# Block-diagonal 64-column operands in the triangular inverses, and two element-wise steps moved into the input projections

### What is the reference?

```
# even mixer                                       h: (tokens, 1024)
cols = h @ w_in;  g_cols, r_cols = split(cols)     # GLA | RWKV, 14 tiles of 128 features
prev = concat([s_shift, r_cols[:-1]])              # each sample: its stored row
xr = r_cols + (prev - r_cols) * mu                 # token shift
new_shift = r_cols[-1]
# RWKV, per head:  S = S diag(w) + (S (-kk)) (kk*a)^T + v k^T ;  y = S r   (token by token)
# odd mixer
sq, sk, sv, dqkv, dz, da, db = split(h @ w_in)
y[t] = silu(sum_i dqkv[t - 3 + i] * dn_conv[i])    # i = 0..3, 1536 channels, rows before t=0 from s_conv
A = tril(beta * (k k^T) * decay, -1);  tv, tk = solve(I + A, ...)   # delta rule, by chunks
```

### What was edited?

1. **`unit_inverses`.** In the merges the four quarters become two halves of 64 rows. The stationary operand is 64x64 with the two 32x32 blocks of a half on its diagonal and zeros beside them: `ltd` from `lt` (POOL clears and fills it), `xd` from X (ACT writes it in two copies of all 128 partitions, each scaled by a column of 0 and 1 from the constants). The moving operand keeps 32 columns. Only U comes from TensorE; V is made by DVE's 32x32 block transpose after the masked copy. TensorE's first transposes and ACT's copies of them go. `wide` shares the room of `ltd`. The tail is the same.
2. **Token shift.** It leaves `gla_states` for the even projection, tile by tile: ACT writes mu times the previous column (and the samples' rows) and the last rows, DVE adds (1 - mu) times the tile in one instruction, two tiles behind each level's keys. SP loads `state_shift` in `start`, and stores the last rows at the head of `gla_states`.
3. **Convolution.** It leaves `stick_prompt` for the odd projection, whose weights are put in a new order (`ODD_ORDER`), so that the 12 tiles come first. DVE's sums of tile `a` stand in `beside[a + 1]`; those of tile 0 wait for POOL, and POOL for `state_conv`, which SP loads after the first tile is scaled. POOL keeps the last rows tile by tile, ACT applies Silu two tiles later, SP stores the rows in the same stage.

The core of the diff:

```diff
+ODD_ORDER = [*range(DQ, DZ), *range(SQ, DQ), *range(DZ, ODD_TILES)]
...
@@ start, gla_pool, gla_scalar @@
+                sp.dma_start(self.shift_parts()[0], self.d["state_shift"]).then_inc(self.shift_loaded.sem, 16)
                 self.feed(sp, following.at + SLOTS)
+        self.shift_prepared(pool)
+            for k in (2 * i, 2 * i + 1):
+                self.shift_shares(act, leg, k)
+    def keys_and_shift(self, dve, i):
+        self.gla_keys(dve, i)
+        for k in (2 * i, 2 * i + 1):
+            self.shift_tile(dve, k)
+    def shift_prepared(self, pool):
+        nc, (_, _, stay, mixed) = self.nc, self.shift_parts()
+        for m in mixed:
+            nc.gpsimd.memset(m[:, 0:1], 0.0)
+        nc.gpsimd.tensor_scalar(stay, self.param("mu"), -1.0, 1.0, ALU.mult, ALU.add).then_inc(self.shift_cleared.sem, 1)
+    def shift_shares(self, act, leg, k):
...
+        nc.scalar.activation(m[:, 1:T], x[:, 0:T - 1], ACT.Copy, scale=mu)
+        nc.scalar.activation(m[:, T:N], before[:, j], ACT.Copy, scale=mu)
+        nc.scalar.activation(last[:, j], x[:, T - 1:N], ACT.Copy).then_inc(self.shift_ready.sem, 1)
+    def shift_tile(self, dve, k):
...
+        nc.vector.scalar_tensor_tensor(x, x, stay[:, j:j + 1], mixed[k % 2], ALU.mult, ALU.add).then_inc(self.shift_done.sem, 1)
...
@@ unit_inverses: tensor @@
                         if n == 0:
-                            pe.wait_ge(*after(self.scalar_out, 1, g))
+                            pe.wait_ge(*after(self.pool_out, 1, g))
                         for h in range(8):
-                            for q in quarters:
-                                ins = nc.tensor.matmul(narrow(g, q)[:, h], lt[g][q, h, q], uv[g][q, 1, h], start=True, stop=True)
+                            for half in (lower, upper):
+                                ins = nc.tensor.matmul(narrow(g, half)[:, h], ltd[g][half, h], uv[g][half, 1, h], start=True, stop=True)
...
                         for h in range(8):
-                            for q in quarters:
-                                nc.tensor.matmul(both(g, q)[:, 0, h], xs[g][q, h], uv[g][q, 0, h], start=True, stop=True)
-                        for h in range(8):
-                            for q in quarters:
-                                ins = nc.tensor.matmul(both(g, q)[:, 1, h], uv[g][q, 0, h], xs[g][q, h], start=True, stop=True)
+                            for half in (lower, upper):
+                                ins = nc.tensor.matmul(narrow(g, half, 1)[:, h], xd[g][half, h], uv[g][half, 0, h], start=True, stop=True)
@@ unit_inverses: scalar, vector, gpsimd @@
+                        for x in range(2):
+                            ins = nc.scalar.activation(xd[g][:, :, quarters[x]], narrow(g), ACT.Copy,
+                                                       scale=self.cst[:, EVEN_BLOCKS_AT + x:EVEN_BLOCKS_AT + x + 1])
-                        self.dve.tell(nc.vector.copy_predicated(uv[g], merge.unsqueeze(2).to_broadcast([P, 2, 8, BLOCK]), both(g)),
-                                      self.vector_out)
+                        self.dve.step(nc.vector.copy_predicated(uv[g][:, 0], merge, narrow(g, bank=1)))
+                        transposed(g)
+                def transposed(g):
+                    flat = uvs[:, g]
+                    self.dve.tell(nc.vector.transpose(flat[:, 1], flat[:, 0]), self.vector_out)
+                for g in range(groups):
+                    pool.wait_ge(*after(self.vector_out, 0, g))
+                    for n, q in enumerate(quarters):
+                        ins = nc.gpsimd.tensor_copy(ltd[g][q, :, quarters[n % 2]], lt[g][q, :, q])
...
@@ feed_forward: sync, vector @@
+                    self.feed(sp, legs[3].at + 2 * SLOTS)
+                    self.tile_read(sp, legs[3], 0)
+                    sp.dma_start(earlier, self.d["state_conv"]).then_inc(self.conv_loaded.sem, 16)
+                    self.feed(sp, self.lin["out1"].at + SLOTS)
+                    sp.wait_ge(self.conv_kept.sem, self.conv_kept.at(14))
+                    self.store(sp, self.d["p_conv"], kept)
+                    self.store(sp, self.d["s_conv"], later)
+                    sums = {a + 1: (lambda a=a: self.conv_sums(dve, a)) for a in range(12)}
+                    self.projected(dve, legs[3], next_norm, ODD_ORDER, sums)
+    def conv_rows(self, pool, leg):
+        pool.wait_ge(self.conv_loaded.sem, self.conv_loaded.at(16))
...
+        for a in range(12):
+            self.tile_read(pool, leg, a)
+            nc.gpsimd.tensor_copy(pc[:, a], x[:, a, T - 3:T])
+            nc.gpsimd.tensor_copy(sc[:, a, 2], x[:, a, T:N]).then_inc(self.conv_kept.sem, 1)
+    def conv_scalar(self, act, leg):
+        for a in range(14):
+            if a >= 2:
...
+                self.act.step(nc.scalar.activation(x[:, a - 2], y[:, a % 2], ACT.Silu))
+            if a < 12:
+                self.tile_read(act, leg, a)
+                nc.scalar.activation(y[:, a % 2], x[:, a], ACT.Copy, scale=w[:, 3, a:a + 1]).then_inc(self.conv_scaled.sem, 1)
+    def conv_sums(self, dve, a):
+        if a == 0:
+            dve.wait_ge(self.conv_kept.sem, self.conv_kept.at(2))
...
+            self.dve.step(nc.vector.scalar_tensor_tensor(
+                y[:, a % 2, lag:T], x[:, a, 0:T - lag], w[:, i, a:a + 1], y[:, a % 2, lag:T], ALU.mult, ALU.add))
```

More of the change, by code:

```diff
@@ L87, in constants @@
     for i, n in enumerate(MERGES):
[L88 to L91, removed]
+        at = MERGE_AT + i * BLOCK
+        out[:, at:at + BLOCK] = np.tile(m[f"level{n}"][:BLOCK, :BLOCK], (P // BLOCK, 1))
+    for x in range(2):
+        out[:, EVEN_BLOCKS_AT + x] = np.arange(P) // BLOCK % 2 == x
     out[:, PAIRS_AT:PAIRS_AT + BLOCK] = np.tile(m["level1"][:BLOCK, :BLOCK], (P // BLOCK, 1))
@@ L699, in _ @@
             def _(sp):
-                self.feed(sp, self.lin["out1"].at + SLOTS if not last else down.at + down.units)
-                if last:
+                if not last:
+                    _, _, kept, _, earlier, later, _ = self.conv_parts()
+                    self.feed(sp, legs[3].at + 2 * SLOTS)
[5 more added lines that the diff above has]
+                    self.store(sp, self.d["s_conv"], later)
+                else:
+                    self.feed(sp, down.at + down.units)
                     for o in range(KT):
@@ L918, in shift_parts @@
     def shift_parts(self):
[L921 to L939, removed]
@@ L940, in shift_parts @@
-        return sh, last, r, first, tiles
+        before = self.cut(self.G_SHIFT, R_TILES, B)
+        last = self.cut(self.G_SHIFT + 112, R_TILES, B + 1)
+        stay = self.cut(self.G_SHIFT + 238, R_TILES)
+        mixed = [self.c[:, EVEN_TILES + x] for x in range(2)]
+        return before, last, stay, mixed
+    def shift_prepared(self, pool):
[3 more added lines that the diff above has]
+        nc.gpsimd.tensor_scalar(stay, self.param("mu"), -1.0, 1.0, ALU.mult, ALU.add).then_inc(self.shift_cleared.sem, 1)
@@ L1387, in unit_inverses @@
         xs = [self.cut(x_at + 256 * g, 8, BLOCK) for g in range(groups)]
-        wide = [self.cut(wide_at + 512 * g, 8, 64) for g in range(groups)]
+        ltd, xd = ([self.cut(at + 512 * g, 8, 64) for g in range(groups)] for at in (ltd_at, xd_at))
+        wide = ltd
         quarters = [slice(BLOCK * q, BLOCK * (q + 1)) for q in range(4)]
@@ L1417, in _ @@
                     fill(pe, g, 2 * g)
-                for g in range(groups):
-                    pe.wait_ge(*after(self.vector_out, 1, g))
-                    for h in range(8):
-                        for q in quarters:
-                            ins = nc.tensor.matmul(narrow(g, q)[:, h], uv[g][q, 0, h], self.const("ident")[q, q], start=True, stop=True)
-                    ins.then_inc(self.tensor_out.sem, 1)
                 for n in range(n_merge):
@@ L1448, in _ @@
                 for g in range(groups):
[L1449 removed]
+                    pe.wait_ge(*after(self.scalar_out, 1 + n_merge, g))
                     for h in range(8):
@@ L1469, in _ @@
                     ins.then_inc(self.tensor_out2.sem, 1)
-                self.tensor_out.count += (3 + n_merge + 1) * groups
+                self.tensor_out.count += (1 + n_merge + 2) * groups
                 self.tensor_out2.count += (n_merge + 2) * groups
```

172 lines of the change are left out of this document (80 added, 92 removed).

### Where does the old version spend its time?

One profiled execution on the slowest core, in us unless ns is written; L12 is line 12 of the kernel. 1 busy time (PEld: TensorE's weight loads), 2 busy tenths in 40 slices (PEclk: granted clock), 3 DMA queues, 4 the chain that ended last, 5 costly groups with the idle time before them and its releaser, 6 DMA issues. The chain is left out here.

```text
span 2398.7 us, 47344 instructions
## 1 busy us (share of the span) xinstructions
PE 2081.4 (87%) x21385; PEld 1940.3 (81%) x21385; DVE 1232.2 (51%) x1512; ACT 479.3 (20%) x734; POOL 170.3 (7%) x128
## 2 busy tenths in 40 slices
PE   7996545696998999999999978756589889999999
PEld 6996435686996799999999965446489759999999
DVE  6767461225843455554444448343476336555532
ACT  2111430113204211111000028431321232111100
POOL 2111010101200100000110010001030001000000
PEclk9997665588998999999999989855899999999999
DMA  4221000001438132233222241200034542222321
GB/s 180 82 78 58 17 19 5 3 2 47 131 125 315 54 97 88 88 96 109 86 77 88 96 131 34 79 2 3 40 106 158 192 185 90 88 92 92 108 97 60
DMA packets 52426, 209.61 MB, mean 87 GB/s; under 512 B 6450, under 2 KB 7090, under 8 KB 46258
## 3 DMA queue, kind: packets, MB, share of 16 engines
q1 hardware_dynamic: 52274, 207.37, 25.4%
HBM read 193.94 MB, written 13.40 MB: 86 GB/s over the span
## 5 line engine op out<-in xcount | busy, mean ns | idle before, releaser
L394 PE MATMUL ps<-mx_hi,w_hi 128*128 128x260 f32 x2560 | 518.7, 284 | 15.2 <-DVE w_lo L371 9.9
L394 PE MATMUL ps<-mx_hi,w_lo 128*128 128x260 f32 x2560 | 516.5, 283 | 0.0
L394 PE MATMUL ps<-mx_lo,w_hi 128*128 128x260 f32 x2560 | 515.8, 283 | 0.0
L394 PEld LDWEIGHTS ps<-mx_hi,w_hi 128*128 128x128 f32 x2560 | 395.5, 189 | 19.0 <-DVE w_lo L371 10.1
L394 PEld LDWEIGHTS ps<-mx_hi,w_lo 128*128 128x128 f32 x2560 | 395.5, 189 | 0.0
L394 PEld LDWEIGHTS ps<-mx_lo,w_hi 128*128 128x128 f32 x2560 | 394.4, 189 | 0.0
L369 DVE CAST w_hi<-w 128x1024 fp32r<-128x1024 f32 (+1 forms) x256 | 186.9, 730 | 349.4 <-PE ps L394 342.3
L371 DVE TENSOR_TENSOR w_lo<-w,w_hi 128x1024 fp32r<-128x1024 f32 (+1 forms) x256 | 329.4, 1287 | 8.8
L394 PE MATMUL ps<-hid_hi,w_hi 128*128 128x260 f32 x704 | 141.8, 283 | 0.0
L394 PE MATMUL ps<-hid_hi,w_lo 128*128 128x260 f32 x704 | 141.7, 283 | 0.0
L394 PE MATMUL ps<-hid_lo,w_hi 128*128 128x260 f32 x704 | 141.3, 282 | 0.0
(11 more groups left out here) (479 smaller groups left out, 2909.0 us busy)
## 6 DMA issues: line engine op xcount, KB each, us to landing
w<-in_w_gu SPq DMA_DIRECT2D x88, 512.0 KB, 3.7
w<-in_w_in SPq DMA_DIRECT2D x56, 512.0 KB, 3.7
w<-in_w_down SPq DMA_DIRECT2D x32, 704.0 KB, 4.1
w<-in_w_xkv SPq DMA_DIRECT2D x32, 512.0 KB, 3.6
scr<-in_mem_k SPq DMA_DIRECT2D x10, 1024.0 KB, 9.7
scr<-in_mem_v SPq DMA_DIRECT2D x10, 1024.0 KB, 11.2
w<-in_w_out SPq DMA_DIRECT2D x16, 512.0 KB, 3.7
w<-in_w_xq SPq DMA_DIRECT2D x16, 512.0 KB, 3.7
```

The costliest lines, as they stand in the source:

```text
L394: ins = nc.tensor.matmul(self.ps[:, 2 * (o % 2) + s, 0:b - a], w[:, k, :], v[:, x, a:b], start=first, stop=last)
```

### How long did it take before?

| what | value |
|---|---|
| time, median of 3 runs | 2405.79 us (2405.52 to 2407.76) |
| the profiled execution | 2400.66 us, of which 2398.7 are the span shown |
| PE busy | 2081.4 us, 87% of the span |
| DVE busy | 1232.2 us, 51% |
| ACT busy | 479.3 us, 20% |
| POOL busy | 170.3 us, 7% |
| mean granted TensorE clock | 0.90 of full speed |

### What was predicted before the run?

Bounds were read by stage: TensorE in the odd projection, TensorE's issue stops in the inverses, DVE in GLA states, dependent steps in stick-breaking. Terms -12.4 - 36.5 - 17.2 + 5.1 - 4.5 = -65.5 gave 2340 us, range 2322 to 2362.

### Did it help?

The kernel now needs 3.1% less time.

The changed kernel takes 2330.52 us (median of 4 runs, 2327.47 to 2333.21) beside 2405.65 before: a ratio of 0.9686 (95% interval 0.9669 to 0.9703). The forecast was 2340, 65.5 us less in the profile's terms; it became 75 less by the medians, and 73.2 less from one profiled execution to the other (2400.66 to 2327.47).

A forecast was written before the change was run, and what follows sets the result against it.

The forecast's parts named there:

- The step that priced a pair at 53.4 ns: Inverses' merges: 64x64 load and multiply pairs, two halves at once, cost 53.4 ns each (bounds 27 and 109).
- the bound of 40: RWKV's inverses: forecast -36.5 us, with bounds of -30 to -40.
- Cheap pairs: Rival, inverses: pairs run at 27 ns because the clock rises to 2.4 GHz; 2304 us; chance 0.08.
- 13.6 us without a gap at 0.50: Argument against a higher clock in the inverses: TensorE busy 13.60 of 13.60 us around a 64x64 row, clock staying 0.50.
- Gaps by count: Rival, inverses: the issue gap returns after every 128 pairs whatever their length; +20, 2360 us; chance 0.08.
- DVE as a bound: Rival, odd projection: POOL's copies collide with DVE, passing the tile period by up to 1 us, twelve times; 2352; chance 0.08.
- the halves: Rival, inverses: tiles on the two halves don't overlap, 107 ns a pair; +82, 2422 us, slower; chance 0.04.
- the full gaps: Rival, inverses: the idle 59.8 us belong to the stage and stay; sum -5.8, 2400 us; chance 0.02.
- States stage: GLA states: token shift removed from DVE, -12.4 us; the state sum's 1024 KB store then ends the stage.
- Odd projection: Convolution moved in: +5 us (+2 to +9), 4.4 lost once behind POOL's sums and 0.7 for a clock that may fall.
- Stick-breaking: Convolution moved out: -4.5 us (-1 to -8), from six head periods at 11.2 us, less a clock loss.
- I give 1.7 back: Stick-breaking: 1.7 us taken off the -6.2 gain, since a period with TensorE idle 3.41 us may lower the clock.

The follow-up runs named there:

- Experiment 3: Changed kernel with the merges' products back to 32x32 operands on four quarters, V still from DVE's transposes; 2334.26 us, ratio 0.9708.
- experiment 5: Changed kernel with 32x32 operands on four quarters, V from DVE, each multiplying 64 moving columns instead of 32, heads descending; 2339.74 us, one run.
- experiment 11: Changed kernel with the heads of each product in descending order, all moving operands 32 columns wide; 2325.32 us, one run.
- experiment 12: Changed kernel with heads descending and only the very first product of the first merge 64 columns wide in either inverse, all others 32; 2310.28 us, one run.
- experiment 8: Changed kernel in which the GLA states stage no longer waits for its samples' store to land; 2328.91 us, one run.
- Experiment 7: Changed kernel with stick-breaking's loop reordered: ACT makes the next head's exponential after the first of a head's four weights and copies the output itself; 2319.92 us, ratio 0.9651.

### Why was the prediction right, and where it was off?

**The inverses, right in the mechanism, 5.2 us short.** The step that priced a pair at 53.4 ns from two rows of other operations was exact, and so were the merges (54.7 and 27.4 forecast, 54.8 and 27.2 found) and the start (-4.6, found -4.5). The term that was put at nothing is the tail, taken as unchanged because its code is; with it RWKV's stage won 40.4, just past the bound of 40. The tail took 26.5 us after the merges before and 22.3 after (13.3 and 12.3 in the delta rule). Groups on PE of the kernel before, 447.9 to 474, and of the one after, 400.3 to 423:

```profile
L1452 PE MATMUL ps<-scr 32*32 32x32 f32 x128 | 4.1, 237 | 0.6 <-issue 0.6
L1454 PE MATMUL ps<-scr 32*32 32x32 f32 x64 | 4.0, 237 | 1.5 <-issue 1.5
L1446 PE MATMUL ps<-scr 32*32 32x32 f32 x128 | 3.8, 236 | 2.1 <-issue 2.1
```

```profile
L1495 PE MATMUL ps<-scr 32*32 32x32 f32 x64 | 3.8, 236 | 0.5 <-issue 0.5
L1487 PE MATMUL ps<-scr 32*32 32x32 f32 x128 | 3.6, 236 | 0.0
```

Of 4.2 us of stops on issue in it 0.5 are left. The merges before it now run slower than their instructions come, so the next blocks are there when the tail starts. Experiment 3 fits that reading: its merges run out of instructions again, and its tail, the same code, took 25.2 us with 2.8 of stops. No run varied the tail by itself.

**What the gain was.** The prediction put it down to the stops on issue. Experiments 3 and 5 show that more exactly: the merges took as long as their blocks of instructions needed to come, 24 before (3072 pairs), 16 with V from DVE alone. Taking U's transpose off TensorE is most of the gain (86.5 to 56.0); the 64-row operands add 1.2 us in the merges, and move the bound from the blocks to TensorE at 1.2 GHz. That second step gave little at once, but only after it could a higher clock pay: quarters at 1.00 take 57, halves 32.

**Cheap pairs, a rival at 0.08.** It did not happen: 0.50 throughout RWKV's merges. But the argument against a higher clock was a weak one, and that the clock stayed was in part luck. "13.6 us without a gap at 0.50" shows that work can stay at 0.50, not that it must; with one wide product ahead the same narrow products ran at 1.00 (experiments 11 and 12). The 53 ns for a load of 64 columns that the Trainium skill gives in "TensorE: Matmul & The Clock Gate", section "LDWEIGHTS (loading the stationary operand)", would make, as an estimate, 27 with two at once. That is near what the pairs cost at 1.00, 29.2 ns, and half of what they cost at 0.50, 53.4.

**Gaps by count, DVE as a bound, the halves, the full gaps.** None: no issue idle in 1024 pairs, no loss per tile, 53.4 ns with two halves at once. POOL's copy of three columns took 0.65 us beside DVE's sums in the odd projection instead of 0.19, but DVE had 0.9 us to spare.

**States stage: right** (-12.8 for -12.4), with the store as its end in the profiled run; in others ACT's copy comes as late (experiment 8).

**Odd projection: +2.6 for +5.1.** The place and the chain were right, two sizes in it were not. POOL's sums took 2.6 us and not 3.84 (its three products 0.41 us each, 0.83 in the old place, where DVE worked beside them), the load landed 3.7 us after its issue instead of 4, and the clock did not fall after the stop.

**Stick-breaking: -2.8 for -4.5.** The step that failed is "I give 1.7 back": the clock fell not once but in every second head, and cost 1.7 each time. The one period that lacked the convolution before, 11.2, was a short one of such a loop and not its mean. Taking 27 us off DVE won 1.5 us in the first period and 1.2 in the six after it. Experiment 7 shows the loop behind it: DVE's and ACT's own work was not the bound; cutting the chain of dependent steps, with the same work, wins 12.4.

**The rest.** 9.8 us lie between the forecast and the median: 5.2 from the inverses, 2.5 from the odd projection, less 1.7 from stick-breaking, 0.5 from the states stage and the even projection, 1.2 from stages that the change doesn't touch, and 2.0 because the run profiled lies 3.1 under its median and not 5.1. Of the untouched, the first cross attention took 116.1 before and 113.0 after; other runs of the same code show either value, so it is no part of the change.

### What carries over to other kernels?

Where TensorE idles on "issue" between bursts of equal count, count instructions, not columns or flops: short fp32 matmuls can run out of instructions, and moving a product to an idle engine is worth more than making it cheaper. Work taken off a busy engine is worth little where the period is a chain of dependent steps; read the period of one round that lacks that work, and several of them, since the clock may alternate between rounds. And a TensorE that never stands still can yet run at half clock: try the same stream behind a wider product before taking the lower clock as given.

### What did the runs show of the hardware that was not expected?

- The same 32-column products, issued without a stop, ran at a granted clock of 0.50 for 54.7 us in one run and at 1.00 for 26.1 us in another; the only difference in the code was that one product ahead of them had 64 columns.
- Doubling the moving columns of a matmul made the stage faster (85.9 to 64.0 us), since the clock went from 0.50 to 1.00 and a pair from 53.4 to 29.2 ns.
- Instructions for TensorE come in packets of 16 KB, one per 3.5 to 3.8 us where TensorE waits for them, whatever its clock (16 blocks of work in 56.0 us at 0.50 and in 56.7 mostly at 1.00).
